# Projections of the latents' heads in halves, with the scores that follow them two steps at a time, and the head norm moved by a step

**Profile.** One profiled execution on the slowest core, in us unless ns is written; L12 is line 12 of the kernel. 1 busy time (PEld: TensorE's weight loads), 2 busy tenths in 40 slices (PEclk: granted clock), 3 DMA queues, 4 the chain that ended last, 5 costly groups with the idle time before them and its releaser, 6 DMA issues.

```text
span 3233.2 us, 70717 instructions; the slowest of 8 cores (3220.7 to 3233.2 us)
## 1 busy us (share of the span) xinstructions
PE 2967.8 (92%) x26768; PEld 1767.2 (55%) x26768; DVE 1622.3 (50%) x4057; ACT 1993.0 (62%) x2675; POOL 329.4 (10%) x512
## 2 busy tenths in 40 slices
PE   5989999998999999989999998999998879899896
PEld 3545666544566654456666454566554645556463
DVE  3355554534555635255554525565445453635445
ACT  3547788552777875267889444778855544546453
POOL 0121000001300000130000012200000101010100
PEclk8999999999999999999999999999999989999997
DMA  9512223325222122402223240211016846564451
GB/s 194 98 16 26 26 26 41 55 36 74 28 26 26 20 35 41 72 14 26 26 26 54 41 71 3 23 13 17 15 65 144 115 64 97 82 79 89 43 100 52
DMA packets 285353, 169.81 MB, mean 53 GB/s; under 512 B 168544, under 2 KB 276320, under 8 KB 282976
## 3 DMA queue, kind: packets, MB, share of 16 engines
q0 software_dynamic: 228544, 99.11, 26.4%
q1 hardware_dynamic: 56480, 66.20, 6.9%
HBM read 230.81 MB, written 33.55 MB: 82 GB/s over the span
## 4 chain that ended last, share of the span: by engine, by line
PE 77%; ACT 8%; DVE 5%; issue 5%; DMA 3%; POOL 1%; another core or an unknown queue 0%; DVEq 0%; ACTq 0%; POOLq 0%; SPq 0%
PE ps L639 33%; PE ps L1017 18%; PE ps L980 12%; PE ps L903 11%; ACT arena L1161 6%; DMA mixT<-w_ada 1%; DVE arena L1580 1%; DMA wblk<-w_in 1%; DVE mixT L1580 1%; DMA arena<-dfts 1%; POOL arena L2174 1%; ACT arena L1165 1%; DVE arena L1593 1%; DVE xT L1580 1%; PE ps L699 1%
## 5 line engine op out<-in xcount | busy, mean ns | idle before, releaser
L1161 ACT ACTIVATE arena<-ps 128x1024 bf16<-128x1024 f32 (+2 forms) x1430 | 1351.4, 1024 | 368.9 <-PE ps L980 334.0
L1017 PE MATMUL ps<-arena 128*128 128x129 bf16 (+1 forms) x11232 | 828.7, 219 | 51.0 <-ACT arena L1161 19.7
L1017 PEld LDWEIGHTS ps<-arena 128*128 128x128 bf16 x11232 | 617.5, 98 | 372.4 <-issue 369.3
L980 PE MATMUL ps<-arena 64*128 64x512 bf16 (+3 forms) x3168 | 527.0, 362 | 57.5 <-ACT arena L1161 26.9
L1580 DVE TENSOR_TENSOR arena<-arena 128x512 f32<-128x512 bf16 (+2 forms) x594 | 409.0, 692 | 94.2 <-ACT arena L1161 47.1
L903 PE MATMUL ps<-hT,wblk 128*128 128x512 bf16 x1536 | 376.1, 385 | 0.0
L1593 DVE COPY arena<-ps 128x387 f32<-128x387 f32 (+4 forms) x344 | 157.8, 501 | 389.0 <-PE ps L1017 329.4
L639 PE MATMUL ps<-hT,wblk 128*128 128x512 bf16 x1280 | 288.5, 387 | 25.4 <-DMA wblk<-w_in 14.2
L980 PEld LDWEIGHTS ps<-arena 64*128 64x128 bf16 x3168 | 141.0, 93 | 261.7 <-issue 175.7
L639 PE MATMUL ps<-wblk,hT 128*128 128x128 bf16 (+1 forms) x3584 | 276.9, 235 | 4.8 <-DMA wblk<-w_in 4.2
L1593 DVE CAST arena<-ps 128x512 bf16<-128x512 f32 x176 | 121.8, 692 | 294.3 <-PE ps L903 159.9
(11 more groups left out here) (136 smaller groups left out, 2537.3 us busy)
## 6 DMA issues: line engine op xcount, KB each, us to landing
wblk<-w_ada POOLq DMA_DIRECT2D x20, 1024.0 KB, 9.0
wblk<-w_in POOLq DMA_DIRECT2D x76, 256.0 KB, 6.7
arena<-dfts SPq DMA_DIRECT2D x16, 1024.0 KB, 7.1
wblk<-w_in POOLq DMA_DIRECT2D x12, 1024.0 KB, 10.4
wblk<-w_out POOLq DMA_DIRECT2D x10, 1024.0 KB, 8.8
arena<-xs SPq DMA_DIRECT2D x16, 512.0 KB, 11.0
mixT<-w_in POOLq DMA_DIRECT2D x20, 256.0 KB, 7.0
ys<-arena SPq DMA_DIRECT2D x8, 512.0 KB, 7.9
```

The costliest lines, as they stand in the source:

```text
L980: mm = pe.e.matmul(out=M.psum.ap[:, b0 + lane, col:col + n * 128], lhsT=KT[rows, j * 128:(j + 1) * 128], rhs=QT[rows, s.q0 + qt0 * 128:s.q ...
L1017: mm = pe.e.matmul(out=acc, lhsT=et[:, lane, col + t * 128:col + (t + 1) * 128], rhs=vv, start=bank not in begun, stop=s.last, skip_group_ ...
L1161: return act.e.activation(**kw).then_inc(M.act_wrote.up(name), 1)
```

**Timings so far.**

| | before |
|---|---|
| time, median of 3 runs | 3224.03 us (3222.3 to 3542.12) |
| profiled execution: its own time | 3234.42 us |
| its span, slowest of 8 cores | 3233.2 us |
| spans of the 8 cores | 3220.7 to 3233.2 us |
| TensorE (PE) busy | 2967.8 us, 92% |
| ScalarE (ACT) busy | 1993.0 us, 62% |
| VectorE (DVE) busy | 1622.3 us, 50% |
| chain that ended last | PE 77%, ACT 8%, DVE 5%, issue 5%, DMA 3% |
| PE in the second layer's heads, 1000 to 1025 us | 24.88 of 25 us, granted clock 1.00 |
| ACT in the same stretch | 19.06 of 25 us |

**Reference program.**

```python
def diff_attention(q, k, v, lam):            # q, k: (b, s, 4, 2, 64), v: (b, s, 4, 128)
    ...
        s = jnp.einsum('bqhcd,bkhcd->bhcqk', qblk, k).astype(jnp.float32) * scale
        p = jax.nn.softmax(s, axis=-1)
        w = p[:, :, 0] - lam * p[:, :, 1]
        return jnp.einsum('bhqk,bkhd->bqhd', w.astype(v.dtype), v)
...
# in mixer_layer, for the latents (k, v: 2048 latent and 256 context tokens):
    proj = h @ w_in                          # q, k, v of every head are slices of it
    ...
    oa = diff_attention(apply_rope(qa, cos_a, sin_a), k_all, v_all, lam)
    oa = (rms_norm(oa, diff_g) * (1.0 - lam_init)).reshape(b, s, A_WIDTH)
    ...
    mix = jnp.concatenate([oa, ob, oc], axis=-1) * jax.nn.silu(z)
```

**Patch.** For the latents alone: (1) the units of heads 1 to 3 are cut in two parts (4 of a q's or k's 8 matmuls, 16 of a v's 32), except block 0's v, and the parts get places of their own, five in block 0 and six in blocks 1 to 3, where there were three; every step behind such a place issues two steps' scores. In block 3, v comes first. (2) `ck` goes from step 14 of block 3 to step 10 of block 1. (3) The pieces of the head norm move: the join from 1 to 2 steps behind the end of a block, the squares from 2 to 5, logarithm and multiplication from 9 to 10 (step 9 of the next block, counted from 0), the transpose from 12 to 13, and VectorE's multiplication comes ahead of that step's units. Prompt steps keep their order.

```diff
--- before.py
+++ after.py
@@ -296,18 +296,17 @@
         turns, tail = [], []
         for s in self.steps:
             if s.last:
-                pieces = (("ratio", "join", "square") if self.sample else (None, "square")) if s.h < 4 else ("sink",)
-                for n, piece in enumerate(pieces):
-                    if piece is None:
-                        continue
+                pieces = (((0, "ratio"), (2, "join"), (5, "square")) if self.sample else ((1, "square"),)) if s.h < 4 else (
+                    (0, "sink"),)
+                for n, piece in pieces:
                     at = s.i + n
                     if at < len(self.steps):
                         self.steps[at].sums.append((s, piece))
                     else:
                         tail.append((at, (piece, s.i, 0)))
             if s.last and s.h < 4:
-                turns.append((s.i + (12 if self.sample else 4), ("ta",) + s.job))
-                later = s.i + (9 if self.sample else 3)
+                turns.append((s.i + (13 if self.sample else 4), ("ta",) + s.job))
+                later = s.i + (10 if self.sample else 3)
                 if later < len(self.steps):
                     self.steps[later].rstd.append(("rstd",) + s.job)
                 else:
@@ -354,11 +353,12 @@
 
 
             at = {}
-            for b, places in enumerate(((5, 9, 17), (3, 8, 17), (3, 8, 17), (1, 5, 9))):
-                parts = [(u,) + p for u in (("q", h, b), ("k", h, b), ("v", h, b)) for p in self.parts_of(u)]
+            for b, places in enumerate(((4, 6, 8, 10, 17), (1, 3, 6, 8, 15, 17), (1, 3, 6, 8, 15, 17), (0, 2, 4, 6, 8, 10))):
+                units = [("q", h, b), ("k", h, b), ("v", h, b)] if b < 3 else [("v", h, b), ("q", h, b), ("k", h, b)]
+                parts = [(u,) + p for u in units for p in ([(0, 1, 1)] if b == 0 and u[0] == "v" else self.parts_of(u))]
                 for place, part in zip(places, parts):
                     at.setdefault(base + 18 * b + place, []).append(part)
-            at.setdefault(base + 54 + 14, []).append((("ck", h, 0), 0, 1, 1))
+            at.setdefault(base + 18 + 10, []).append((("ck", h, 0), 0, 1, 1))
             return at
 
         def place_mods(units, base):
@@ -409,6 +409,8 @@
 
     def parts_of(self, u):
 
+        if self.sample and 0 < u[1] < SIDE and u[0] in ("q", "k", "v"):
+            return [(0, 1, 2), (1, 2, 2)]
         if self.sample and u[1] == 0:
             if u[0] in ("q", "k"):
                 return [(0, 3, 8), (3, 6, 8), (6, 8, 8)]
@@ -1985,11 +1987,13 @@
             dve_close(M, dve, lay, s)
         elif s.last:
             dve_free(M, dve, lay, s)
+        for u in (s.rstd if lay.sample else []):
+            dve_unit(M, dve, lay, u)
         for u in s.units:
             dve_unit(M, dve, lay, u)
         for s_, piece in s.sums:
             dve_sums(M, dve, lay, s_, piece)
-        for u in s.rstd:
+        for u in ([] if lay.sample else s.rstd):
             dve_unit(M, dve, lay, u)
 
     for s in lay.steps:
```

**After the run.** New time over old: 0.9962, so close to no change.

| | before | after |
|---|---|---|
| time, median | 3222.97 us (6 runs) | 3214.36 us (6 runs) |
| ratio of the times, 95% interval | | 0.9962 [0.9947, 0.9976] |
| profiled execution, span of the slowest core | 3233.2 us | 3207.3 us |
| spans of the 8 cores | 3220.7 to 3233.2 us | 3196.5 to 3207.3 us |
| PE / ACT / DVE busy | 92% / 62% / 50% | 92% / 63% / 50% |

The ratio says 12 us less (0.0038 of 3223), the interval 8 to 17. Before and after were not profiled in their median executions, so the 26 us between the two spans are too many; the ratio is what counts. Two of the changed kernel's six executions and one of the kernel's before had one die at a lower clock and were longer; the ratio leaves them out.

A forecast was written before the change was run, and what follows sets the result against it. The prediction took TensorE to set the pace in the stretches that the change touches. Its terms, 13 + 4 - 5 = 12 us saved, gave 3212 us, with 3199 to 3228 us as the range.

The forecast's parts named there:

- A doubling is worth 0.10 us; 132 more of them, 13 us in all.: Latents' heads, TensorE: two steps' scores issued together save 0.10 us; 11 more per head, 132 in 12 heads: 13 us.
- 4 us more from single steps paced by ScalarE.: Single steps that ran at ScalarE's 0.94 us rather than 0.88 give up to 0.06 us more each: another 4 us.
- Halves have no fixed cost, and idle ScalarE time filled is worth nothing.: Split projection units: a half takes about 0.91 us of a whole's 1.82; only TensorE time counts, not idle ScalarE time.
- In block 3 the first half of v waits 0.4 us for the shared bank, 5 us in all.: Block 3's start: TensorE waits some 0.4 us while VectorE empties the bank of block 2's v; 5 us in 12 heads.
- The logarithm delays one pair per block, as before.: Head norm's logarithm on ScalarE: still delays one pair of scores per block, as before the change; no term in the sum.
- The moves of join, squares, multiplication and transpose lie on engines with slack.: Head norm's moved pieces: they lie on engines with slack; no term in the sum.
- The strongest way to the other side: With doublings every second step, scores wait for two exponentials: 0.15 us lost at each of 276 parts, about 3253 us.

**Why the prediction was right, and which of its terms were not.**

The forecast was 3212 us (3199 to 3228), 12 us saved; measured were 3214.36 us, by the ratio 0.9962 also 12 us saved. The main cause was named rightly: TensorE sets the pace in the latents' heads, the change issues the scores of two steps together (a doubling) 22 times per head in place of 12, and every turn from products to scores and back that falls away shortens TensorE's work. Shown by taking only those added doublings away from a kernel that had the halves, the new places, and the head norm and the context keys' transpose as before: the ratio to the kernel before went from 0.9913 to 0.9995, 26 us. That the total also fits is luck: a gain twice as large as forecast met losses that the forecast had put at nothing. The 44 blocks below are those from the end of head 0's first block to the end of head 2's last, 11 in each of four layers.

- *A doubling is worth 0.10 us; 132 more of them, 13 us in all.* This was the mis-sized term. There are 120 more (161 pairs in the trace before, 281 after), as the last place of block 2 and the first of block 3 are neighbours and make one pair, and each is worth 0.20 to 0.22 us: 26 us by the measured times. The 0.10 came from a pair followed by single scores, 1.66 us against 1.76 for two single steps. Those next scores need a bank that the pair's first exponential has to free, so the 1.66 hold a short wait that the trace doesn't report as idle time (0.49 us to the exponential's start, 1.02 for it, and 0.15 to the scores that follow); that reading is argued from durations, not isolated:

```profile
478.13 8.37 ACT L1161 ACTIVATE arena<-ps 128x1024 bf16<-128x1024 f32 x9 [1.04 <-PE ps L980]
```

The pair's scores began at 477.64, the first of these nine exponentials took 1.02 us, and the next scores began at 479.30. In the changed kernel a pair is followed by half a unit, which needs no exponential: two steps and half a unit take 2.42 us doubled and 2.63 us single.
- *4 us more from single steps paced by ScalarE.* Not separable. Halves and new places without the added doublings came out at ratio 0.9995 [0.9984, 1.0006]. In the 44 blocks (medians of the cores) they took 950.3 us against 950.9, with 17.0 us of TensorE's reported waits against 9.7, so some 8 us of other time fell away; which of it is this term the traces don't say.
- *Halves have no fixed cost, and idle ScalarE time filled is worth nothing.* Held. The same kernel left the time where it was, while ScalarE's idle time from 290 to 525 us fell from 48.3 to 43.0 us. A half took 0.96 us from its start to the next scores and not half of a whole unit's 1.82, but the products ahead of it are 0.10 us shorter than ahead of scores (0.46 and 0.56), which evens it out.
- *In block 3 the first half of v waits 0.4 us for the shared bank, 5 us in all.* Held: 0.29 us in each of 12 heads, 3.5 us.
- *The logarithm delays one pair per block, as before.* Failed. TensorE's wait for ScalarE in the 44 blocks was 8.5 us in 20 places before, and no pair was issued in two pieces; it was 10.0 us in 45 places after, and at 44 of them a pair is issued in two pieces, as here: 0.92 us in place of 0.54. With the head norm's pieces put back (and the context keys' transpose late in both), 942.1 us of these blocks became 927.8, and the wait for ScalarE went from 10.0 to 0.6. By the measured times the head norm's moves cost 13 us there.
- *The moves of join, squares, multiplication and transpose lie on engines with slack.* Failed, twice. VectorE and ScalarE have idle time, but both work in order, and what is queued behind an instruction that isn't ready waits with it. Moving the logarithm alone back to step 8 gained nothing (0.9957 against 0.9962): ScalarE then stood 1.43 us waiting for the late squares with exponentials behind. The Trainium skill's TensorE: Matmul & The Clock Gate, section Architectural detail: the array is 16× 32×32, not 1× 128×128, calls the queues of ScalarE and VectorE strict FIFO. This trace agrees: the exponentials behind that logarithm needed nothing from it and stood those 1.43 us all the same. And the context keys' transpose, which the prediction didn't cost at all, shares its one bank with the finished block's: TensorE waited 0.9 us there in each of 12 heads, 11 us, behind VectorE's rotation of k. With that transpose alone put back late in the head, it waited as long itself (12.5 us, ratio 0.9952 against 0.9962), as the units' new places put the rotation of k ahead of it there too.
- *The strongest way to the other side: 0.15 us lost at each of the 276 parts while scores wait for two exponentials.* Didn't happen: a pair every second step with half a unit behind it ran at 2.42 us, its scores unwaited for, except where the logarithm stood between. Scores held up by exponentials were the right mechanism for that one pair per block.

The sum as the runs have it: 26 us from the doublings and about 2, not clear of noise, from halves and places, whose gain pays for their waits at the bank (28 us with the head norm and the context keys' transpose left alone, ratio 0.9913), less 16 us that the head norm's moves and the early transpose of the context keys give back (0.9913 to 0.9962), is 12. Of the 16 the head norm's part is shown with the transpose late (13 us), and moving the transpose early added 3, within the interval; in a kernel with the transpose early the same moves of the head norm gain 8 us, as they take the two transposes apart. The two parts can't be added one by one.

**What to carry to other kernels.**

When two kinds of matmul alternate and TensorE is the bound, grouping them is a gain in itself; price a group by what follows it in the changed order, and see whether the row that you take the price from hides a wait of its own. An instruction on an engine with slack is free only if its input is ready at its place in the queue and nobody needs what stands behind it: ask both for every move, above all for a small one. With one bank for several users, putting one of them elsewhere moves the wait as long as the engine that empties it is busy at both places.

**What the runs showed of the hardware that was not expected.**

Eight products (128x129) are followed by scores of 64 rows only after 0.56 us, by a unit of 128 rows after 0.46, and the second eight of sixteen in a row cost 0.46 as well: the turn from 128-row products to 64-row scores costs about 0.10 us, and single scores take 0.33 to the products where two together take 0.54, 0.12 less than twice 0.33. It is these two turns, not the matmuls, that a doubling saves: 0.22 us by these rows, 0.20 to 0.22 by the runs. What makes the turn cost that was not isolated. An instruction of 128x4 elements on ScalarE, 0.50 us for the two of a logarithm, cost TensorE 0.38 us where it fell into a pair (44 pairs of the changed kernel took 0.94 us on average in place of 0.54) and nearly nothing where ScalarE was idle (0.6 us in 44 blocks).
